# A streaming encoder layer on eight cores: rotation ahead of a strip's attention, scans and turns behind it, u projected ahead of q, k and v

## The chip, the cores and the metric

One Trainium2 chip; the kernel runs on all 8 cores, each with its own tokens. The time is that of the slowest core, in microseconds (us) on the device. Engines: TensorE (PE) multiplies, VectorE (DVE), ScalarE (ACT) and GpSimd (POOL) work element by element, SyncE (SP) issues DMAs.

## The reference

```
x0 = LayerNorm_in(x)
[q|k|v|u] = x0 @ w_in                                  # 512, 128, 128, 512 wide
A = sliding-window attention(q, k, v)                  # 8 heads, 2 kv heads, chunks of 64, sinks
h_t = a * h_(t-1) + B u_t  (complex, diagonal)         # 32 groups of 16 channels, 64 states each
S = GLU(GELU(Re(C h) + D u))
h = LN1(alpha * x0 + concat(A, S) @ w_out)
y = LN2(alpha * h + SwiGLU(h))                          # inner width 2816
```

4 prompts of 4096 tokens and 32 sample sequences of 64 tokens with cached k, v and states. A core has 2048 prompt tokens (and recomputes the state that enters them from the 2048 tokens ahead) and 256 sample tokens.

## The kernel before

The front part works in strips of 512 tokens (four tiles of 128). Strips 0 to 3 are the tokens ahead: only their u is projected, stacked by DMAs into V (`Vp`), and reduced by `history` to the entering state. Strips 4 to 7 are the core's own prompt tokens, strip 8 (`SAMP`, two tiles) its sample tokens. Then all engines meet at a barrier, and the feed-forward network (`_ffn`) runs in three parts.

A strip s above 4 runs so. TensorE: `attention(s)` (scores, values, and between them the four tiles of `mix(s-1, m)`, the output projection of the strip before), `states(s)` (B u of whole chunks of 8 steps, into the four PSUM banks BIG, which scores use too), the projections of strip s+1, `ssm_out(s)` (convolution within chunks with Kst, and C times the rotated states Hb), `glu(s, half)`. VectorE: `z1` (mix plus residual), `norm` (softmax division), LN1 statistics; then `rotate(s)` (four products of BIG with cosine and sine tables into M and G, then two sums), `scan_half` and `turn_half` twice (scan over chunks, rotation back, Hb), `carry`, `y_skip`, statistics of input strip s+2, `cat_ssm`, `ln0_means(s+2)`. GpSimd: `ln0_apply(s+1)`, the reciprocal roots of LN1, the weight casts listed in `CASTS` (DMAs that turn a piece of w_down into bf16), `residual(s)` (normalise, scale and shift the input tile again, three passes per tile), the roots of input strip s+2. SyncE: stores of h transposed (`store_hT`) and of z1, loads of x and xr, `stack_u(s+1)`.

The order on each engine is the program's order, written out by hand. PSUM tiles come from two lists: `TP_SEQ` (transposes, two banks TP) and `ACC_SEQ` (everything else, two banks ACC); a tile may be taken when the one two places ahead of it is evacuated, and counters of both lists (`wait_acc_written`, `wait_acc_free`) are what other engines wait on. GpSimd's lines that matter:

```
CASTS = {4: ((2, (5, 0)), (3, (5, 2)), (4, (5, 3)), (5, (5, 8))), 5: ((8, (6, 4)), (9, (6, 7))),
         6: ((10, (7, 4)),)}
...
    for k, key in CASTS.get(s, ()):
        cast(k, ("proj",) + key)        # waits until that projection group is written
    ...
    residual(s)                         # waits for h_rdy, the end of turn_half(s, 1)
    ...
    if s + 2 < NSTRIP:
        ln0(s + 2)
```

Here (6, 4) is group 4 of strip 6: groups 0 to 3 are u, 4 to 7 q, 8 k and 9 v. `ust` is one buffer for the u of strips 0 to 3, `Vo` one stacked V for strips 4 to 8, `hTb` (in the memory of M and G) holds h transposed until it is stored.

## Time and profile before

| what | value |
|---|---|
| median of 3 runs (lowest to highest) | 1071.68 us (1071.12 to 1072.07) |
| the profiled execution | 1072.43 us, span of the slowest core 1070.8 us |
| spans of the 8 cores | 1062.9 to 1070.8 us |
| PE busy, share of the span | 865.8 us, 81% |
| DVE | 543.8 us, 51% |
| ACT | 370.3 us, 35% |
| POOL | 347.7 us, 32% |

The span goes from the first to the last instruction of a core; the execution takes 1.6 us more. Busy times are sums over the whole span, so they say nothing of which wait ends last in a stage.

### The profile page before, as it was taken

Reading aid. Unit: us, or ns where it says so; the run is one execution under the profiler, and the core shown is the slowest. Engines: PE = TensorE matmul, PEld = TensorE weight load, DVE = VectorE, ACT = ScalarE, POOL = GpSimd, SP = SyncE. Lnnn points to the kernel's source line nnn. Section 1 sums busy time; section 2 is a strip of 40 time slices with the busy share of each in tenths; the row PEclk is TensorE's granted clock in tenths of the full one; section 3 lists DMA queues with packets and bytes.
Section 4 is the critical chain, followed back from the end, with each engine's and each line's share of the span. In section 5 each row is a group of like instructions: output and inputs, shape, how many; then the busy total and the mean of one; then the engine's idle time right before and its main releaser. Section 6 shows DMA issues by size and latency. Waiting matters only on the chain. (4 is left out here: it accounts for less than half of the span.)

```text
span 1070.8 us, 20296 instructions; the slowest of 8 cores (1062.9 to 1070.8 us)
## 1 busy us (share of the span) xinstructions
PE 865.8 (81%) x7400; PEld 487.8 (46%) x7400; DVE 543.8 (51%) x967; ACT 370.3 (35%) x590; POOL 347.7 (32%) x303
## 2 busy tenths in 40 slices
PE   1547864776778778466759999999999999999997
PEld 1224533333434435433426555445665445666543
DVE  7987984564955856727322232452223363223355
ACT  5546342453556556344231231212122122113120
POOL 2569103083092171260400114331005142002243
PEclk9967896888879889887779999999999999999999
DMA  8745526904713503216649995118854324856021
GB/s 243 170 90 142 130 41 125 189 23 99 181 47 130 139 20 128 82 26 181 174 136 231 235 208 100 66 52 200 173 100 78 81 79 129 158 90 118 1 79 79
DMA packets 52592, 127.30 MB, mean 119 GB/s; under 512 B 9360, under 2 KB 25488, under 8 KB 52496
## 3 DMA queue, kind: packets, MB, share of 16 engines
q0 software_dynamic: 16592, 45.91, 26.7%
q1 hardware_dynamic: 35904, 80.09, 22.8%
q8 instruction: 62, 1.02, 0.4%
q14 instruction: 34, 0.28, 0.1%
HBM read 143.10 MB, written 30.10 MB: 162 GB/s over the span
## 5 line engine op out<-in xcount | busy, mean ns | idle before, releaser
L1904 PE MATMUL BIG<-d_hT,d_wgu 128*128 128x256 bf16 (+1 forms) x1376 | 233.6, 328 | 6.7 <-DVE d_actT L2007 6.7
L1904 PEld LDWEIGHTS BIG<-d_hT,d_wgu 128*128 128x128 bf16 x1376 | 135.6, 99 | 97.7 <-issue 8.7
L1916 PE MATMUL d_down<-d_wdn,d_actT 128*128 128x512 bf16 x792 | 171.4, 379 | 0.0
L2007 DVE TENSOR_TENSOR d_actT<-BIG,d_sgq 128x512 bf16<-128x512 f32 (+1 forms) x88 | 49.0, 558 | 170.3 <-PE BIG L1904 157.9
L1916 PEld LDWEIGHTS d_down<-d_wdn,d_actT 128*128 128x128 bf16 x792 | 77.5, 98 | 92.8
L1904 PE MATMUL ACC<-d_hT,d_wgu 128*128 128x256 bf16 (+1 forms) x688 | 118.0, 325 | 0.5 <-DVE d_actT L2007 0.5
L2032 POOL DMA_DIRECT2D d_wgu<-w_gate_up x62 | 33.2, 535 | 256.1 <-PE BIG L1904 177.3
L574 PE MATMUL ACC<-tT,w_inb 128*128 128x512 bf16 (+1 forms) x288 | 81.0, 439 | 26.2 <-DMA w_inb<-w_in 6.8
L1935 ACT ACTIVATE d_sgq<-BIG 128x512 bf16<-128x512 f32 (+1 forms) x88 | 43.1, 490 | 169.6 <-PE BIG L1904 161.7
L556 PE MATMUL TP<-identb,xb 128*128 128x128 bf16 x416 | 40.4, 259 | 75.4 <-ACT xb L921 38.6
L1904 PEld LDWEIGHTS ACC<-d_hT,d_wgu 128*128 128x128 bf16 x688 | 67.3, 98 | 44.8 <-issue 1.0
L784 PE MATMUL ACC<-w_outb,catT 128*128 128x512 bf16 x288 | 68.5, 394 | 6.9 <-DVE Atok L1510 4.4
L1947 ACT ACTIVATE d_z<-d_z,d_nmr,d_rstd 128x1024 f32<-128x1024 f32 x17 | 21.1, 1241 | 148.0 <-DVE d_nmr L1980 148.0
L556 PEld LDWEIGHTS TP<-identb,xb 128*128 128x128 bf16 x416 | 32.2, 117 | 80.6 <-issue 80.2
L950 ACT ACTIVATE tT<-TP,consts_t 128x512 bf16<-128x512 bf16 (+1 forms) x88 | 57.4, 744 | 25.6 <-PE TP L556 25.6
L2007 DVE TENSOR_TENSOR d_actT<-ACC,d_sgq 128x512 bf16<-128x512 f32 (+1 forms) x44 | 24.5, 558 | 77.4 <-PE ACC L1904 76.8
L574 PEld LDWEIGHTS ACC<-tT,w_inb 128*128 128x128 bf16 x288 | 30.3, 111 | 67.5 <-issue 51.4
L1968 DVE TENSOR_TENSOR d_z<-d_down,d_r1q 128x512 f32<-128x512 f32 x36 | 24.8, 688 | 57.4 <-PE d_down L1916 56.9
L1637 POOL TENSOR_TENSOR rstd<-rstd,mhalf 128x2 f32<-128x2 f32 x26 | 18.1, 702 | 107.6 <-DVE rstd L1193 107.6
L2060 POOL TENSOR_TENSOR d_yo<-d_z,d_G 128x1024 f32<-128x1024 f32 x17 | 40.0, 2353 | 30.5 <-ACT d_z L1947 30.5
L1935 ACT ACTIVATE d_sgq<-ACC 128x512 bf16<-128x512 f32 (+1 forms) x44 | 21.6, 490 | 81.7 <-PE ACC L1904 80.6
L2038 POOL TENSOR_TENSOR d_r1q<-d_r1q,d_B 128x1024 f32<-128x1024 f32 x18 | 46.2, 2583 | 7.7 <-DVE d_r1q L1959 7.6
(207 smaller groups left out, 1279.4 us busy)
## 6 DMA issues: line engine op xcount, KB each, us to landing
d_wgu<-w_gate_up POOLq DMA_DIRECT2D x66, 512.0 KB, 7.0
z_sc<-xr SPq DMA_DIRECT2D x18, 512.0 KB, 5.7
d_r1q<-z_sc SPq DMA_DIRECT2D x18, 512.0 KB, 11.6
xt<-xprev SPq DMA_DIRECT2D x16, 512.0 KB, 9.6
xt<-xmain SPq DMA_DIRECT2D x16, 512.0 KB, 6.9
xr<-xmain SPq DMA_DIRECT2D x16, 512.0 KB, 12.1
y_main<-d_yo SPq DMA_DIRECT2D x16, 512.0 KB, 2.6
wdn_bf<-w_down POOLq DMA_DIRECT2D x11, 512.0 KB, 9.5
```

Source lines behind the costliest of these rows:

```text
L556: ins = pe.transpose(out=bank[:, k2 * 512 + m * 128:k2 * 512 + (m + 1) * 128], in_=xb[:, m, kt * 128:(kt + 1) * 128], identity=identb[:])
L574: ins = pe.matmul(bank[:, 0:W], lhsT=w_inb[:, kt, c0:c0 + 128], rhs=tT[:, kt, 0:W], start=st, stop=sp_)
L784: ins = pe.matmul(out, lhsT=catT[:, kt, m * 128:(m + 1) * 128], rhs=w_outb[:, kt, h * 512:(h + 1) * 512], start=kt == 0, stop=kt == KT - 1)
L950: ins = act.activation(out=dst[:, kt, 0:WID[s]], in_=bank[:, k2 * 512:k2 * 512 + WID[s]], func=AF.Identity, scale=gcol[:, gi, kt:kt + 1], ...
L1904: ins = pe.matmul(gu_bank(u, g)[:, 0:cn], lhsT=wgu[b][:, kt, g * 128:(g + 1) * 128], rhs=hT[p % 2][:, kt, c0:c0 + cn], start=kt == 0, stop ...
L1916: ins = pe.matmul(dnb[h][:], lhsT=actT[:, j, n * 128:(n + 1) * 128], rhs=wdn[:, j, h * 512:(h + 1) * 512], start=j == 0, stop=j == NJ - 1)
L1935: act.activation(out=sgq[u % 2][:, 0:cn], in_=gu_bank(u, 0)[:, 0:cn], func=AF.Silu).then_inc(si, 1)
L1968: dv.tensor_tensor(out=z2[m][:, h * 512:(h + 1) * 512], in0=dnb[h][:], in1=r1q[n % 4][:, h * 512:(h + 1) * 512], op=ALU.add).then_inc(za, 1)
L2007: dv.tensor_tensor(out=actT[:, j, c0:c0 + cn], in0=gu_bank(u, 1)[:, 0:cn], in1=sgq[u % 2][:, 0:cn], op=ALU.mult).then_inc(am, 1)
L2032: pl.dma_start(out=wgu[b][:].rearrange("p a b -> p (a b)"), in_=dr["w_gu"][q % NJ]).then_inc(w_in[b], 16)
L2038: pl.tensor_tensor(out=r1q[n % 4][:], in0=r1q[n % 4][:], in1=B1[:], op=ALU.add).then_inc(r_b, 1)
L2060: pl.tensor_tensor(out=yo[m][:], in0=z2[m][:], in1=G2[:], op=ALU.mult).then_inc(y_m, 1)
```

## The change

In strips 5 to 8 TensorE issues `states(s)` and the first mix tile ahead of the scores, VectorE the four products of `rotate(s)` ahead of everything else of the strip, and the sums (`rotate_sums`) behind the first `z1`; scores wait until BIG has been read (`s_fr` one higher). The other three mix tiles move up by one place. Scans and turns follow the attention directly. Behind the attention TensorE projects the four groups of u first; q, k and v come beside and behind the GLU (`BESIDE_GLU`). V is stacked in two alternating buffers, and u of strips 0 to 3 alternates between `ust` and the second of them. `hTb` is gone: h is turned into `tT`, and the evacuation of the next strip's x into `tT` waits for the store. In the prologue history rounds start earlier, `conv_tables` is cut in two, the LN0 statistics of strip 5 stand between history rounds, and GpSimd applies them ahead of the w_out load. The dynamic DMA scratch is 4096 bytes instead of 8192, and the first part of `_ffn`'s memory that is kept free is 4 KB larger. `CASTS` is the same.

```diff
-U_GROUPS, Q_GROUPS, KV_GROUPS = [0, 1, 2, 3], [4, 5, 6, 7], [8, 9]
+U_GROUPS = [0, 1, 2, 3]
+BESIDE_GLU = ((4, 5), (6,), (7, 8, 9))
 
 
...
+    ACC_SEQ += [(("mix", _s - 1, 0, h), "dve") for h in range(2)]
     for _m in range(4):
-        if _s > 4:
-            ACC_SEQ += [(("mix", _s - 1, _m, h), "dve") for h in range(2)]
+        if _m < 3:
+            ACC_SEQ += [(("mix", _s - 1, _m + 1, h), "dve") for h in range(2)]
         if _m < TILES[_s]:
             ACC_SEQ += [(("pv", _s, _m, kv), "dve") for kv in range(2)]
     if _s + 1 < NSTRIP:
+        ACC_SEQ += [(("proj", _s + 1, n), "act") for n in U_GROUPS]
+    ACC_SEQ += [(("ssm", _s, c), "dve") for c in range(4)]
+    if _s + 1 < NSTRIP:
         ACC_SEQ += [(k, "act") for k in kvo_first(_s + 1)]
-        ACC_SEQ += [(("proj", _s + 1, n), "act") for n in Q_GROUPS + KV_GROUPS]
-        ACC_SEQ += [(k, "act") for k in kvo_last(_s + 1)]
-        ACC_SEQ += [(("proj", _s + 1, 0), "act")]
-    ACC_SEQ += [(("ssm", _s, c), "dve") for c in range(4)]
     for _h in range(2):
         if _s + 1 < NSTRIP:
-            ACC_SEQ += [(("proj", _s + 1, U_GROUPS[1 + _h]), "act")]
+            ACC_SEQ += [(("proj", _s + 1, n), "act") for n in BESIDE_GLU[_h]]
         ACC_SEQ += [(("glu", _s, c), "act") for c in (2 * _h, 2 * _h + 1)]
     if _s + 1 < NSTRIP:
-        ACC_SEQ += [(("proj", _s + 1, U_GROUPS[3]), "act")]
+        ACC_SEQ += [(("proj", _s + 1, n), "act") for n in BESIDE_GLU[2]]
+        ACC_SEQ += [(k, "act") for k in kvo_last(_s + 1)]
 ACC_SEQ += [(("mix", SAMP, _m, h), "dve") for _m in range(2) for h in range(2)]
 ACC_AT = {k: n for n, (k, _) in enumerate(ACC_SEQ)}
...
 def build_nc():
-    nc = bass.Bass("TRN2", target_bir_lowering=False, dynamic_dma_scratch_size=8192)
+    nc = bass.Bass("TRN2", target_bir_lowering=False, dynamic_dma_scratch_size=4096)
     with ExitStack() as top:
...
+        Vo = [sb("Vo%d" % i, [128, 4, 4, 2 * NC], BF16) for i in range(2)]
         cosT = sb("cosT", [128, 16, NC + 1], F32)
...
             eng.wait_ge(acc_act if ACC_ENG[n] == "act" else acc_dve, ACC_FREE[n])
+
+        def last_proj(s):
+
+            if s >= NPREV + 2:
+                return (kvo_last(s) or [("proj", s, 9)])[0]
+            return ("proj", s, {NPREV - 1: 5, NPREV: 9, NPREV + 1: 7}.get(s, 3))
 
...
+            return Vo[s % 2][:] if is_out(s) else Vp[:, s]
+
+        def u_rows(s):
+
+            if is_out(s):
+                return u2[s % 2][:]
+            return Vo[1][:] if s % 2 else ust
 
         def by_phase(ap):
...
-                    if s > NPREV:
-                        sp.wait_ge(acc_mm, ACC_AT[("ssm", s - 1, 3)] + 1)
-                    src = u2[s % 2][:] if is_out(s) else ust
+                    if s > NPREV + 1:
+                        sp.wait_ge(acc_mm, ACC_AT[("ssm", s - 2, 3)] + 1)
+                    src = u_rows(s)
...
                     sp.wait_ge(tp_ev, TP_AT[("h", s, 3)] + 1)
                     c0 = row0(s) * 128
-                    sp.dma_start(out=dr["hT"][:, :, c0:c0 + WID[s]], in_=h_turned(s)[:, :, 0:WID[s]]).then_inc(hT_o, 16)
+                    sp.dma_start(out=dr["hT"][:, :, c0:c0 + WID[s]], in_=tT[:, :, 0:WID[s]]).then_inc(hT_o, 16)
 
                 def store_z1(s):
...
                     if s + 2 < NSTRIP:
-                        sp.wait_ge(s_mm, s - NPREV + 1)
                         for m in range(TILES[s + 2]):
                             load_x(4 * (s + 2) + m)
...
-                        pe.wait_ge(v_in, 256 * (s + 1))
+                        pe.wait_ge(v_in[s % 2], 256 * (s // 2 + 1))
                         if s > NPREV:
-                            pe.wait_ge(at_ex, 2 * (row0(s) + TILES[s]))
+                            pe.wait_ge(at_ex, 2 * row0(s))
                         else:
                             pe.wait_ge(hh_fr, 16)
...
                     P = row0(s) + m
                     if m == 0:
-                        pe.wait_ge(s_fr, max(1, s - NPREV))
+                        pe.wait_ge(s_fr, s - NPREV + 1)
                         if b == 0:
                             for n in range(4, 10):
...
                     if s == NPREV:
                         proj(s + 1, FILL[0])
+                    else:
+                        states(s)
+                        mix(s - 1, 0)
                     scores(s, 0, 0)
                     scores(s, 0, 1)
                     for m in range(4):
-                        if s > NPREV:
-                            mix(s - 1, m)
-                        elif m > 0:
+                        if s > NPREV and m < 3:
+                            mix(s - 1, m + 1)
+                        elif s == NPREV and m > 0:
                             proj(s + 1, FILL[m])
                         if m + 1 < TILES[s]:
                             scores(s, m + 1, 0)
@@ -827,7 +839,8 @@
                         if m == 2 and NPREV < s < SAMP:
                             transposes("x", s + 1, (0,))
                     if NPREV < s < SAMP:
-                        transposes("x", s + 1, (1, 2))
+                        transposes("x", s + 1, (1, 2, 3))
+                        attn_tr(s, 3)
 
...
-                transposes("x", 3)
+                transposes("x", 3, (0, 1))
+                history(0)
+                transposes("x", 3, (2,))
+                history(1)
+                transposes("x", 3, (3,))
                 for n in range(4):
                     proj(3, (n,))
-                    if n > 0:
-                        history(n - 1)
+                    history(2 + n)
                 proj(3, (4, 5))
-                history(3)
                 transposes("x", 4, (0, 1))
-                history(4)
+                history(6)
                 transposes("x", 4, (2,))
-                history(5)
+                history(7)
                 transposes("x", 4, (3,))
-                history(6)
-                proj(4, (0,))
-                history(7)
-                for n in range(1, 4):
+                proj(4, (0, 1))
+                history(8)
+                for n in (2, 3):
                     proj(4, (n,))
                     history(7 + n)
-                conv_tables()
+                conv_tables(range(4))
                 history(11)
-                for n in range(4, 8):
+                conv_tables(range(4, 8))
+                history(12)
+                for n in range(4, 7):
                     proj(4, (n,))
-                    history(8 + n)
-                proj(4, (8, 9))
+                    history(9 + n)
+                proj(4, (7, 8, 9))
                 states_turning(4, 5)
                 attention(NPREV)
...
-                        transposes("x", s + 1, (3,))
-                    states(s, (1, 2, 3))
-                    if s + 1 < NSTRIP:
-                        attn_tr(s, 3)
-                        kv_out(s + 1, kvo_first(s + 1))
-                        proj(s + 1, Q_GROUPS + KV_GROUPS)
-                        kv_out(s + 1, kvo_last(s + 1))
-                        proj(s + 1, U_GROUPS[:1])
+                        proj(s + 1, U_GROUPS)
                     else:
                         transposes("h", s - 1)
                     ssm_out(s)
+                    if s + 1 < NSTRIP:
+                        kv_out(s + 1, kvo_first(s + 1))
                     for half in range(2):
                         if s + 1 < NSTRIP:
-                            proj(s + 1, U_GROUPS[1 + half:2 + half])
+                            proj(s + 1, BESIDE_GLU[half])
                         else:
                             ffn_early(0, half)
                         glu(s, half)
                     if s + 1 < NSTRIP:
-                        proj(s + 1, U_GROUPS[3:])
+                        proj(s + 1, BESIDE_GLU[2])
+                        kv_out(s + 1, kvo_last(s + 1))
                 ffn_early(1, 0)
                 ffn_early(1, 1)
...
+                            wait_acc_written(act, last_proj(s - 1))
+                        if s > NPREV + 2:
+                            act.wait_ge(hT_o, 16 * (s - NPREV - 2))
                     elif s < SAMP - 1:
-                        act.wait_ge(y_g, 4 * (s + 2 - NPREV))
-                    elif s == SAMP - 1:
-                        wait_acc_written(act, ("proj", SAMP, 3))
+                        wait_acc_written(act, last_proj(s + 2))
                     else:
                         act.wait_ge(hT_o, 16 * (s - NPREV))
...
-                        ev_proj(s + 1, 0)
+                        ev_proj(s + 1, 2)
+                        ev_proj(s + 1, 3)
                     else:
                         ln1(s - 1, range(4))
                         ev_tT("h", s - 1)
                     gelus(s)
+                    if s + 1 < NSTRIP:
+                        ev_kvo(kvo_first(s + 1))
                     for half in range(2):
                         if s + 1 < NSTRIP:
-                            ev_proj(s + 1, 1 + half)
+                            for n in BESIDE_GLU[half]:
+                                ev_proj(s + 1, n)
                         sigmoids(s, half)
                     if s + 1 < NSTRIP:
-                        ev_proj(s + 1, 3)
+                        for n in BESIDE_GLU[2]:
+                            ev_proj(s + 1, n)
+                        ev_kvo(kvo_last(s + 1))
                 ln1(SAMP, range(2))
                 ev_tT("h", SAMP)
...
                     own.settle()
-                    if s > NPREV + 1:
-                        dv.wait_ge(hT_o, 16 * (s - NPREV - 1))
+                    if s > NPREV:
+                        dv.wait_ge(cat_d, 4 * (s - NPREV))
                     for comp in range(2):
                         own.did(dv.tensor_copy(out=mslot(M, comp)[:, :, 0], in_=Hc[:, comp]))
                     dv.wait_ge(s_mm, s - NPREV + 1)
@@ -1333,6 +1344,9 @@
                                 ins.then_inc(s_fr, 1)
                             else:
                                 own.did(ins)
+
+                def rotate_sums(s):
+
                     own.settle()
                     dv.wait_ge(s_fr, s - NPREV + 1)
...
+                def recur_samp():
+
+                    s = SAMP
                     own.settle()
                     dv.wait_ge(s_fr, s - NPREV + 1)
...
                     history(h)
+                    if h == 9:
+                        ln0_stats(5)
+                    if h == 10:
+                        ln0_means(5)
                 history_end()
-                ln0(5)
                 rotate(4)
+                rotate_sums(4)
                 norm(4, 0)
                 scan_half(0)
...
 
                 for s in range(NPREV + 1, NSTRIP):
+                    if s < SAMP:
+                        rotate(s)
+                    else:
+                        states_samp()
+                    z1(s - 1, 0)
+                    if s < SAMP:
+                        rotate_sums(s)
                     for m in range(4):
-                        if s > NPREV:
-                            z1(s - 1, m)
+                        if m < 3:
+                            z1(s - 1, m + 1)
                         if m < TILES[s]:
                             norm(s, m)
-                        if s > NPREV and m % 2 == 1:
-                            ln1_stats(s - 1, m - 1)
-                    if s > NPREV:
-                        ln1_means(s - 1)
+                        if m % 2 == 0:
+                            ln1_stats(s - 1, m)
+                        if m == 3:
+                            ln1_means(s - 1)
                     if s < SAMP:
-                        rotate(s)
                         for half in range(2):
                             scan_half(half)
                             turn_half(s, half)
                         carry(s)
                     else:
-                        states_samp()
+                        recur_samp()
                     y_skip(s)
                     if s + 2 < NSTRIP:
...
 
-                    wait_acc_written(pl, ("proj", SAMP, 3))
+                    wait_acc_written(pl, ("kvo", 2))
                     pl.dma_start(out=wgu[b][:].rearrange("p a b -> p (a b)"), in_=dr["w_gu"][b]).then_inc(w_in[b], 16)
 
...
-                cast(1, ("proj", 4, 1))
                 pl.wait_ge(g_cm, 2)
                 pl.dma_start(out=w_glub[:], in_=dr["w_glu"].rearrange("(k p) c -> p k c", p=128)).then_inc(wo_in, 16)
+                cast(1, ("proj", 4, 1))
+                ln0(5)
+                ln0_apply(5)
                 wait_acc_written(pl, ("kmm", 7))
                 pl.wait_ge(hh_end, 2)
                 for h in range(2):
                     pl.dma_start(out=w_outb[:, 4 * h:4 * h + 4, :], in_=w_out_v[:, 4 * h:4 * h + 4, :]).then_inc(wo_in, 16)
-                ln0(5)
-                pl.wait_ge(ln0_rs, 12)
                 for i in range(2):
                     for b, rows, cols in ((0, slice(0, 64), slice(64, 128)), (1, slice(64, 128), slice(0, 64))):
                         pl.memset(PT[i][rows, b, :, :, cols], 0.0).then_inc(pz0, 1)
                         pl.wait_ge(pz0, 2 * i + b + 1)
-                ln0_apply(5)
                 for s in range(NPREV, NSTRIP):
                     if NPREV < s < SAMP:
...
         gq = [BIG[:, i, :] for i in range(4)] + [ACC[i][:] for i in range(2)]
-        sb("head", [128, 2048], F32)
+        sb("head", [128, 3072], F32)
         B2 = sb("B2", [128, D], F32)
         G1 = sb("G1", [128, D], F32)
```

## Rows read from the trace of the kernel before

**Rows 1.** Windows by stage: us; busy us (instructions) of PE, PEld, DVE, ACT, POOL; TensorE clock; DMA.

```profile
236.50:314.70 78.20, 56.85 (x762) 30.85 (x764) 51.16 (x93) 34.95 (x55) 33.05 (x25) 0.85 0.45 109
...
461.90:520.00 58.10, 32.33 (x662) 20.73 (x662) 29.93 (x71) 25.10 (x35) 20.64 (x16) 0.72 0.50 150
...
550.00:1070.00 520.00, 508.61 (x2856) 280.34 (x2856) 183.42 (x295) 108.76 (x170) 129.98 (x115) 0.99 0.55 122
```

**Rows 2.** Waits of TensorE between 230 and 550 us: us in total, times, longest.

```profile
PE ACC L724 <- DVE xr L1538: 13.1, 7, 4.8
...
PE ACC L747 <- DVE y L1519: 12.6, 3, 6.0
...
PE ACC L758 <- DVE Hb L1412: 6.5, 3, 4.6
...
PE ACC L758 <- DVE Hb L1480: 3.8, 1, 3.8
```

**Rows 3.** Timeline of GpSimd: start us, us, instruction, count, idle time before it.

```profile
169.06 4.73 POOL L1654 TENSOR_SCALAR xb<-xt,rstd,nmr 128x1024 bf16<-128x1024 f32 x4 [0.31 <-POOL PT L1752]
...
216.04 1.22 POOL L1663 TENSOR_SCALAR xr<-xr,rstd,nmr 128x1024 f32<-128x1024 f32 x1 [7.80 <-DVE Hb L1412]
...
280.62 0.52 POOL L1625 DMA_DIRECT2D wdn_bf<-w_down  x1 [4.86 <-PE ACC L578]
...
294.98 1.20 POOL L1663 TENSOR_SCALAR xr<-xr,rstd,nmr 128x1024 f32<-128x1024 f32 x1 [13.84 <-DMA xr<-xmain]
...
320.38 1.38 POOL L1637 TENSOR_TENSOR rstd<-rstd,mhalf 128x2 f32<-128x2 f32 x2
...
371.11 1.22 POOL L1663 TENSOR_SCALAR xr<-xr,rstd,nmr 128x1024 f32<-128x1024 f32 x1 [18.13 <-DVE Hb L1412]
...
446.56 1.23 POOL L1663 TENSOR_SCALAR xr<-xr,rstd,nmr 128x1024 f32<-128x1024 f32 x1 [21.03 <-DVE Hb L1412]
```

**Rows 4.** Timeline of VectorE, same columns.

```profile
106.87 1.42 DVE L1360 TENSOR_TENSOR M<-BIG,a_T 128x256 f32<-128x256 f32 x4 [4.93 <-PE BIG L675]
...
153.14 1.22 DVE L1369 TENSOR_REDUCE a_Rh<-M 128x8 f32<-128x1024 f32 x1
...
273.25 2.35 DVE L1328 TENSOR_TENSOR M<-BIG,cosT 128x1024 f32<-128x1024 f32 x2
...
277.96 2.36 DVE L1172 TENSOR_TENSOR M<-M,G 128x1024 f32<-128x1024 f32 x2
...
292.31 1.29 DVE L1412 TENSOR_TENSOR Hb<-M,G 128x512 bf16<-128x512 f32 x2
...
321.86 0.16 DVE L1198 SCALAR_TENSOR_TENSOR nmr<-mv,rstd 128x2 f32<-128x2 f32 x1 [0.50 <-POOL rstd L1637]
...
502.55 1.29 DVE L1172 TENSOR_TENSOR M<-M,G 128x512 f32<-128x512 f32 x2
...
510.65 1.29 DVE L1480 TENSOR_TENSOR Hb<-M,G 128x512 bf16<-128x512 f32 x2 [0.17 <-DVE G L1172]
```

**Rows 5.** Timeline of TensorE, same columns.

```profile
61.99 6.19 PE L574 MATMUL ACC<-tT,w_inb 128*128 128x512 bf16 x16 [6.45 <-ACT ustB L968]
...
174.05 1.86 PE L556 MATMUL TP<-identb,xb 128*128 128x128 bf16 x16 [21.98 <-POOL xb L1654]
...
246.03 0.21 PE L724 MATMUL ACC<-vt,PT 128*128 128x65 bf16 x1 [4.80 <-DVE xr L1538]
...
248.54 5.08 PE L784 MATMUL ACC<-w_outb,catT 128*128 128x512 bf16 x16 [1.32 <-DVE Atok L1510]
...
302.12 3.60 PE L574 MATMUL ACC<-tT,w_inb 128*128 128x512 bf16 x8
```

**Rows 6.** Timeline of ScalarE, same columns.

```profile
61.20 1.20 ACT L968 CAST ustB<-ACC 128x256 bf16<-128x256 f32 x4 [11.12 <-DMA a_Vp<-ustB]
```

**Rows 7.** A window of five us with its DMA rate, and the landings of the xr loads.

```profile
335.00:340.00 5.00, 4.45 (x43) 2.27 (x42) 3.77 (x10) 3.01 (x6) 4.31 (x5) 1.00 0.67 241
...
DMA to landing us min/median/max: 4.8/9.9/23.1
```

More of the change, by code:

```diff
@@ L318, in _front @@
             y32 = [skips.enter_context(nc.sbuf_tensor("y32_%d" % i, [128, 512], F32)) for i in range(4)]
-        hTb = sb("hTb", [128, KT, 512], BF16)
-        sb("MG_rest", [128, 576], F32)
+        hold = sb("MG_rest", [128, 2624], F32)
         p_ssm, p_bc, p_cn, p_g = sem("ld_ssm"), sem("ld_bc"), sem("ld_const"), sem("ld_gain")
@@ L332, in _front @@
         d_xb, g_b0, d_bm, g_cm = sem("pool_xb"), sem("pool_zeros"), sem("dve_bm"), sem("pool_cmod")
-        v_in, p_b0 = sem("ld_V"), sem("ld_bias0")
+        v_in, p_b0 = [sem("ld_V%d" % i) for i in range(2)], sem("ld_bias0")
         d_own = sem("dve_own")
@@ L623, in state_tables, with conv_tables @@
                         ins.then_inc(tp_mm, 1)
-                def conv_tables():
+                def conv_tables(groups):
                     pe.wait_ge(g_cm, 2)
@@ L628, in conv_tables @@
                     pe.wait_ge(g_b0, 1)
-                    for g in range(8):
+                    for g in groups:
                         bank = take_acc(("kmm", g))
@@ L668, in history @@
                     if h % 8 == 0:
-                        pe.wait_ge(v_in, 256 * (2 * ph + 2))
+                        pe.wait_ge(v_in[0], 256 * (ph + 1))
+                        pe.wait_ge(v_in[1], 256 * (ph + 1))
                     if h >= 2:
@@ L883, in _ @@
                     attention(s)
-                    states(s, (0,))
                     if s + 1 < NSTRIP:
-                        transposes("x", s + 1, (3,))
-                    states(s, (1, 2, 3))
-                    if s + 1 < NSTRIP:
-                        attn_tr(s, 3)
-                        kv_out(s + 1, kvo_first(s + 1))
-                        proj(s + 1, Q_GROUPS + KV_GROUPS)
-                        kv_out(s + 1, kvo_last(s + 1))
-                        proj(s + 1, U_GROUPS[:1])
+                        proj(s + 1, U_GROUPS)
                     else:
@@ L932, in ev_tT @@
                 def ev_tT(kind, s, groups=range(4)):
-                    gi, dst = (0, tT) if kind == "x" else (2, h_turned(s))
+                    gi = 0 if kind == "x" else 2
+                    dst = tT
                     if kind == "x":
@@ L1142, in _ @@
                         ev_attn(s, 3)
-                        ev_kvo(kvo_first(s + 1))
-                        ev_proj(s + 1, 4)
                         ln1(s - 1, (0, 1))
-                        ev_proj(s + 1, 5)
-                        ev_proj(s + 1, 6)
+                        ev_proj(s + 1, 0)
+                        ev_proj(s + 1, 1)
                         ln1(s - 1, (2, 3))
-                        for n in (7, 8, 9):
-                            ev_proj(s + 1, n)
-                        ev_kvo(kvo_last(s + 1))
-                        ev_proj(s + 1, 0)
+                        ev_proj(s + 1, 2)
+                        ev_proj(s + 1, 3)
                     else:
```

21 lines of the change are left out of this document (7 added, 14 removed).

## Prediction

> **What bounds the kernel now.** I read the windows by stage first [rows 1]. From 550 us on TensorE is busy in 508.61 of 520 us at a granted clock of 0.99. That part is the feed-forward network; the change does not touch its order, so I carry it over unchanged. Whatever is won or lost lies in the first 550 us. There the four strips 5 to 8 keep TensorE busy in only 56.85 of 78.2 us (strip 5) and 32.33 of 58.1 us (strip 8), with strips 6 and 7 in between.
>
> Second, who waited for whom [rows 2]. TensorE waited 13.1 us for VectorE's residual sum (L1538), 12.6 us for the skip term of the state-space output (L1519), 6.5 and 3.8 us for the rotated states Hb. These look like VectorE waits, so I followed them on the other engines.
>
> Third, GpSimd's and VectorE's order [rows 3, 4]. GpSimd's `residual(s)` starts when the strip's second half scan is done, at 216.0, 294.98, 371.11 and 446.56 us, and takes 25.4 us (294.98 to 320.38): four tiles of three passes. Behind it stand the reciprocal roots of input strip s+2. VectorE waits for them in `ln0_means` (the multiply at 321.86), and everything of the next strip is queued behind that. So the loop that sets the strip's length is: scan done, residual, root, means, attention, rotation, scan. That loop, not TensorE, gives 79.0, 76.1 and 75.5 us from residual to residual.
>
> Fourth, the prologue [rows 5]. TensorE waits 6.45 us for the buffer of u (ScalarE waits 11.12 us for the stacking DMAs [rows 6]) and 21.98 us for strip 5's normalised input, which GpSimd does only at 169.06, behind the whole history.
>
> **The prologue part of the change.** All ends are measured against the same events of before.
> u of odd strips goes to a second buffer: the 6.45 us go, ScalarE's four normalisations behind them start at 61.8 instead of 69.3 (their means are there at 61.75), so the transposes of strip 2 come 7.7 us earlier. VectorE is then held by its C product until 98.4, 8.5 us before the first history product stands at 106.87 [rows 4]; its sixteen rounds of 2.91 us run from there. Strip 5's statistics, 6.2 us, move in between them; a gap of 1.1 us in the middle goes. The history ends 8.5 − 6.2 + 1.1 = 3.4 us earlier: last reduction at 151.0, the end of `history_end` at 155.4 instead of 158.6. Strip 5's input is now ready at 142, while the last history round and the k, v, q projections keep TensorE until 150.3. ScalarE then scales two gain rows (3.4 us) before it evacuates strip 5's transposes, 154.3 to 160.2 instead of 175.2 to 181.0. The 21.98 us wait is gone and strip 4 starts 20.9 us earlier. Lower bound: 15 us, if ScalarE and the history slip by the 6 us of the moved statistics; upper bound: 22 us, the wait itself. I take 20.9. The w_out load is issued three microseconds earlier and needed 21 us earlier, with some 30 us left, so it stays hidden.
>
> **The strips, step by step.** Strip 4 keeps its order: its means are at 245.3 − 20.9 = 224.4. Now `rotate(5)` comes next on VectorE, the copies and four products, 4.8 us (as 273.1 to 277.9 [rows 4]), last product at 229.2. TensorE's first scores wait for it, since both use BIG. Its states (2.2 us) and first mix tile (3.6 us) lie in front, under GpSimd's residual; then it idles 8 us.
>
> *A*, from the last product to the end of the third tile's values: before, 246.03 to 261.3, 15.3 us, and 15.4 us in strip 6. Ahead of it now stand scores and one mix tile at the lower clock, 6.8 us with the 5.08 us of the row at 248.54 [rows 5]; in strip 5 the cold start is then over (−2). The values' first row is 246.03 [rows 5]. A is 20.0 us in strip 5, 22.4 in strip 6, 22.0 in strip 7. The sums (2.36 us, row 277.96) lie under that mix tile.
> *B*, on to the end of the scans: norm 1.5, statistics 3.05, norm 1.6, means 0.3, scans and turns 13.2 (280.42 to 293.6): 19.7 us. Before it was 32.4 us, since the fourth mix tile and the 7.2 us rotation stood there.
> *C*, from there to the last state-space output: 8.5, 7.1 and 6.6 us before; I take 7.8 and 7.4. The four u projections (7 us) lie under B, even behind the hT store (below).
> *D*, the projections behind it: (·,4) is written 3.4 us later (the cold row at 302.12), (·,7) 14.2 us later: the 12.6 us from 302.12 to 314.7 hold three projections and the two GLU halves, and there are four now, less an overlap.
>
> Now the step that decides. The weight-cast DMAs of GpSimd keep their keys: in strip 5 it waits for projections (6,4) and (6,7) and in strip 6 for (7,4), in the program ahead of `residual`. Before, the later of the two casts of strip 5 was issued at 280.62 [rows 3], 13 us ahead of the scan's end, and it cost nothing. Now they come behind the state-space output and, for (6,7), behind both GLU halves. No row shows residual held by a cast; bounds are nothing (if it could pass) and the full lateness. The program has one stream per engine, so I take the full one.
>
> - Strip 5: 229.2 + A 20.0 + B 19.7 = 268.9 (scan done, 293.6 before); + C 7.8 + D 14.2 = 290.9. Residual starts at 291.5 (294.98 before); + 25.4 + roots 1.4 + means 0.2 + rotation 4.8 = 323.3 last product of strip 6.
> - Strip 6: + 22.4 + 19.7 = 365.4 scan done; + C 7.4 + 3.4 = 376.2; residual at 376.8 (371.11 before, so 5.7 later); + 25.4 + 0.7 + 0.2 + 4.8 = 407.9.
> - Strip 7: no cast. + 22.0 + 19.7 = 449.6, scan done, 3.3 later than before (446.3). So the prologue's 20.9 us are eaten by the casts and by the rotation in front.
>
> Strip 8: its exponentials wait for a memset behind residual(7), + 3.3, or for TensorE's own path with the scores behind the rotation, + 3.9. Only two mix tiles instead of three are left behind them, − 3.6; the mix tile at the lower clock (4.96 us) was a third of them, − 1.3; the sample strip's rotation (3.6 us) lies in front, and behind the last means only sums, scans and turns remain (502.55 to 511.93 [rows 4]), − 3.6. Together − 4.6. The early feed-forward matmuls then catch up with the eight loads of hT0, issued behind the hT store, + 1.5. Sum − 3.1 us.
>
> Of the step that decides, the Trainium skill says (PSUM — Partial Sum Buffer, section Engine vs sequencer instructions) that GpSimd's queue is strictly first in, first out. It speaks against this change: by it residual stands behind the casts, 1068.6 us, and without it the first rival's 1044 us would hold. No row of the trace of before shows a cast that held residual.
>
> **Edits costed at nothing.** Waits on two V semaphores instead of one; the stacking of u ten microseconds earlier, under B and C (if uncovered, 12 us once a strip); w_gate_up loads on another key; the smaller DMA scratch and the moved addresses (a GpSimd issue took 0.5 us with the next one never queued behind a full ring in these strips; if an issue had to wait for a landing, 6 to 10 us a time, it would show in the second half, where one load per 11.8 us leaves room). hT's store: tT is now shared, so ScalarE's evacuation of x(s+1) waits for the 1 MB store. At the 241 GB/s of its window [rows 7] that is 4.4 us and some 2 to land, and it puts the evacuation 2 to 3 us back, under B, which leaves about 1 us.
>
> **Against the time.** The profiled execution took 1072.43 us with a span of 1070.8; the median of the runs is 1071.68, 0.75 less. 1072.4 − 3.1 = 1069.3, less 0.75: 1068.6 us.
>
> **Rivals.**
> 1. The casts do not hold residual. Then it starts in strip 5 when its input has landed, about 277 (the 13.84 us DMA wait [rows 3] shows that this load is late too), and the scan of strip 7 is done 26 us earlier than in my sum; 1044 with 2 us for TensorE becoming the bound. For it: only that such a wait was never binding. Against: the order of the program. 0.07.
> 2. Slower: the hT store. If it lands 12 us after its issue instead of 6 (xr loads took up to 23.1 us to land [rows 7]), the evacuation, the u projections and the state-space output of strips 6 and 7 move 5 and 4 us: + 9, 1077.6. It decides against the change from about 9 us on. 0.13.
> 3. The prologue gives only 16 us, by ScalarE's and GpSimd's order: + 5, 1073.5. 0.17.
> 4. TensorE stays at its lower clock longer behind the new idle stretches (8, 23 and 12 us ahead of scores), 3 us a strip: 1077. 0.13.
> My forecast: 0.50.
>
> **Numbers.** 0.2% is 2.1 us, about what a measurement of this kernel can tell. Faster holds rival 1 and most of my forecast (it reaches 1064 to 1073): 0.55. Same: 0.17, between 1069.6 and 1073.8. Slower: 0.28, from rivals 2 to 4. The range from 1058 to 1079 leaves out rival 1 and the case that two of the others add up. My forecast's own range is 1064 to 1073.
>
> **What would show it.** Right: no 22 us wait ahead of strip 5's transposes and strip 4's scores near 165; the cast of strip 5 on GpSimd waiting for (6,7) until about 291 and that of strip 6 for (7,4) until about 376; TensorE idle some 20 us ahead of the first scores of strip 6, ended by a product out of BIG; the rotation of the sample strip ahead of its scores. Wrong: residual(5) starting near 270 to 280, a strip 4 that starts later than 170, or ScalarE waiting for the hT DMA for more than 4 us.

## The result and the profile after

The changed kernel takes 1109.72 us (1108.25 to 1111.39, four runs) where the kernel before took 1071.88 us beside it: a ratio of 1.0347, 95% interval 1.0318 to 1.0375. The forecast was 1068.6 us with a range from 1058 to 1079. It is slower by 37.8 us, and 41 us above the forecast. Every ratio and every time given here leaves out executions in which one half of the chip ran at a lower clock.

The spans and clocks of three cores in the profiled execution after:

```profile
core 0: 1087.8 us, clock 0.918
...
core 4: 1109.5 us, clock 0.889
core 5: 1100.8 us, clock 0.885
```

The rows below are of core 4, the slowest, unless the text says otherwise. Line numbers have moved: `cast` is L1653, the residual's first pass L1691, the products of `rotate` L1339, `load_xr` L449, `store_cache_rows` L474 to L479, `ssm_out`'s product with Hb L767.

GpSimd's timeline, to be held against [rows 3]:

```profile
198.48 1.22 POOL L1691 TENSOR_SCALAR xr<-xr,rstd,nmr 128x1024 f32<-128x1024 f32 x1 [7.89 <-DVE Hb L1426]
...
290.13 0.60 POOL L1653 DMA_DIRECT2D wdn_bf<-w_down  x1 [28.09 <-PE ACC L586]
...
302.31 0.52 POOL L1653 DMA_DIRECT2D wdn_bf<-w_down  x1 [11.58 <-PE ACC L586]
302.86 1.19 POOL L1691 TENSOR_SCALAR xr<-xr,rstd,nmr 128x1024 f32<-128x1024 f32 x1
...
390.61 0.62 POOL L1653 DMA_DIRECT2D wdn_bf<-w_down  x1 [28.52 <-PE ACC L586]
391.28 1.19 POOL L1691 TENSOR_SCALAR xr<-xr,rstd,nmr 128x1024 f32<-128x1024 f32 x1
...
481.43 1.20 POOL L1691 TENSOR_SCALAR xr<-xr,rstd,nmr 128x1024 f32<-128x1024 f32 x1 [30.78 <-DMA xr<-xmain]
```

There are three held residuals here, and the prediction has two. In strips 5 and 6 the residual follows directly on a cast that TensorE's projections released (L586), as foreseen. In strip 7 no cast stands in front, yet the residual starts at 481.43 and waited for its own input. VectorE's timeline has the last Hb of the three strips, so that the hold can be read off:

```profile
274.59 1.30 DVE L1426 TENSOR_TENSOR Hb<-M,G 128x512 bf16<-128x512 f32 x2
...
374.62 1.29 DVE L1426 TENSOR_TENSOR Hb<-M,G 128x512 bf16<-128x512 f32 x2
...
463.19 1.29 DVE L1426 TENSOR_TENSOR Hb<-M,G 128x512 bf16<-128x512 f32 x2
```

From the end of those rows the residual is held 27.0, 15.4 and 16.9 us. Why the input of strip 7 is late stands in SyncE's waits between 400 and 560 us (total, times, longest) and in its timeline:

```profile
SPq L474 <- ACT kvo L990: 25.9, 1, 25.9
```

```profile
443.20 4.35 SPq L471 DMA_DIRECT2D z_sc<-xr  x4
473.54 0.52 SPq L477 DMA_DIRECT2D kwin_s<-kvo  x1
...
476.12 2.29 SPq L449 DMA_DIRECT2D xr<-xmain  x4
478.56 11.02 SPq L459 DMA_DIRECT2D Vo<-u  x16
```

In SyncE's program `store_cache_rows(0)` stands ahead of `load_xr(7)`, before the change as after it. It waits until ScalarE has copied kvo 1 out of its bank, and the change moved that matmul (`kv_out`) from behind the attention to behind the state-space output. Before, the load was issued at 428.35, 18 us ahead of the residual that needs it:

```profile
428.35 3.62 SPq L440 DMA_DIRECT2D xr<-xmain  x4
```

ScalarE's row after:

```profile
473.10 0.37 ACT L990 COPY kvo<-ACC 128x256 f32<-128x256 f32 x1 [0.38 <-PE ACC L611]
```

So SyncE stood for 25.9 us with the load of the residual's input and the stacking of u(8) behind it. The store itself is four small DMAs.

TensorE's waits between 60 and 560 us, to be held against [rows 2]:

```profile
PE BIG L709 <- DVE G L1339: 41.2, 3, 22.8
PE ACC L767 <- issue: 27.9, 9, 6.3
...
PE BIG L665 <- DMA Vo<-u: 6.3, 1, 6.3
```

The wait put down to "issue" was there before too, and shorter:

```profile
PE ACC L758 <- issue: 15.2, 8, 3.7
```

The waits for the residual sum, the skip term and Hb (13.1, 12.6, 6.5 us) are nearly gone, as the change would have it. In their place stand 41.2 us ahead of the scores, for the rotation's products, and 12.7 us more of "issue" inside the state-space output (27.9 for 15.2), time in which TensorE waited for nothing that the profile shows.

### The profile page after: what moved, and what is told of

The parts are those of the page before. It is cut to its first block and busy times, and to the rows that moved or that the text cites. A ratio compares the mean times of both kernels' runs of the same rounds, so it can differ in the third digit from the quotient of the medians.

```text
span 1109.5 us, 20294 instructions; the slowest of 8 cores (1087.8 to 1109.5 us)
## 1 busy us (share of the span) xinstructions
PE 882.1 (80%) x7400; PEld 490.7 (44%) x7400; DVE 536.1 (48%) x967; ACT 371.0 (33%) x590; POOL 349.8 (32%) x303
## 5 line engine op out<-in xcount | busy, mean ns | idle before, releaser
L564 PE MATMUL TP<-identb,xb 128*128 128x128 bf16 x416 | 38.5, 254 | 65.9 <-ACT xb L932 41.7
L793 PE MATMUL ACC<-w_outb,catT 128*128 128x512 bf16 x288 | 76.1, 426 | 3.2 <-DVE Atok L1528 3.2
L962 ACT ACTIVATE tT<-TP,consts_t 128x512 bf16<-128x512 bf16 (+1 forms) x112 | 74.0, 748 | 11.0 <-PE TP L564 10.1
L564 PEld LDWEIGHTS TP<-identb,xb 128*128 128x128 bf16 x416 | 30.9, 114 | 71.7 <-issue 71.3
L709 PE MATMUL BIG<-qT,kT 64*128 64x512 bf16 x68 | 13.1, 458 | 50.3 <-DVE G L1339 41.2
L1682 POOL TENSOR_SCALAR xb<-xt,rstd,nmr 128x1024 bf16<-128x1024 f32 x22 | 37.7, 1725 | 48.6 <-PE TP L564 46.5
```

Source lines behind the costliest of these rows:

```text
L564: ins = pe.transpose(out=bank[:, k2 * 512 + m * 128:k2 * 512 + (m + 1) * 128], in_=xb[:, m, kt * 128:(kt + 1) * 128], identity=identb[:])
L793: ins = pe.matmul(out, lhsT=catT[:, kt, m * 128:(m + 1) * 128], rhs=w_outb[:, kt, h * 512:(h + 1) * 512], start=kt == 0, stop=kt == KT - 1)
L962: ins = act.activation(out=dst[:, kt, 0:WID[s]], in_=bank[:, k2 * 512:k2 * 512 + WID[s]], func=AF.Identity, scale=gcol[:, gi, kt:kt + 1], ...
L1682: pl.tensor_scalar(out=xb[:, m, :], in0=x_tile(t)[0][:], scalar1=rstd0[:, t:t + 1], scalar2=nmr0[:, t:t + 1], op0=ALU.mult, op1=ALU.add).t ...
```

## The experiments

Fourteen runs of twelve kernels. Each ratio is to the kernel before, run beside it on the same chip.

**e1_casts.** The casts' keys alone.

```diff
-5: ((8, (6, 4)), (9, (6, 7))), 6: ((10, (7, 4)),)
+5: ((8, (6, 0)), (9, (6, 3))), 6: ((10, (7, 0)),)
```

> The kernel after with one edit: the weight-cast DMAs of strips 5 and 6 wait for projections (6,0), (6,3) and (7,0) again, which lie ahead of the scan's end, instead of (6,4), (6,7) and (7,4). Theory (casts held the residual): residual(5) starts within 2 us of its scan's end, near 277 instead of 302.9, residual(6) near 350 instead of 391.3, the wait of residual(7) for xr stays at 25 to 30 us; time 1109.7 - 37 = about 1073 (1067 to 1080). Rival (the loss is TensorE's lower clock, or the queue of SP alone): residual moves, but TensorE is then late instead, and the time stays above 1095.

Ratio 1.0061 (1.0045 to 1.0077), 1078.66 us: 31 us of the 38 are back. GpSimd's timeline of e1:

```profile
277.73 1.19 POOL L1691 TENSOR_SCALAR xr<-xr,rstd,nmr 128x1024 f32<-128x1024 f32 x1 [0.92 <-DVE Hb L1426]
...
354.25 1.22 POOL L1691 TENSOR_SCALAR xr<-xr,rstd,nmr 128x1024 f32<-128x1024 f32 x1 [5.03 <-DVE Hb L1426]
...
454.26 1.20 POOL L1691 TENSOR_SCALAR xr<-xr,rstd,nmr 128x1024 f32<-128x1024 f32 x1 [32.72 <-DMA xr<-xmain]
```

The first two now wait for the scan, the third still for its input. The casts held the residual.

**e2_cache_rows.** SyncE's order alone.

```diff
-                    if s == SAMP - 1:
-                        store_cache_rows(0)
                     load_xr(s)
...
                     if s == SAMP - 1:
+                        store_cache_rows(0)
                         store_cache_rows(1)
```

> The kernel after with one edit: on SyncE, the store of the first sample cache rows stands behind load_xr(7) and stack_u(8) instead of in front of them. Theory (that store, which waits for kvo 1 behind the state-space output, held residual(7) and the stacking of u(8)): residual(7) starts within 2 us of its scan's end, at 465 to 467 instead of 481.4; the wait for V in states(8) goes; time 1109.7 - 17 = about 1093 (1088 to 1097). Rival (the xr load is late for another reason, or TensorE is the bound by then): under 5 us, 1105 or more.

Ratio 1.0226 (1.0204 to 1.0247), 1096.76 us: 13 us. Residual(7) in e2 is released by the scan, and with the casts left in place residual(6) starts at 390.99, as it did after:

```profile
464.50 1.23 POOL L1690 TENSOR_SCALAR xr<-xr,rstd,nmr 128x1024 f32<-128x1024 f32 x1 [14.07 <-DVE Hb L1425]
```

**e3_both.** Both edits.

> The kernel after with both edits: casts on early keys and the cache rows behind load_xr(7) and stack_u(8). Theory (the two holds are the whole loss, and they add): no residual waits more than 2 us behind its scan; 1109.7 - 37 - 17 = 1056, and with TensorE as the bound of strips 6 and 7 between 1050 and 1062, under the kernel before. Rival (the rest of the loss is the rotation in front of attention and the lower clock): it stays at 1070 or above.

Ratio 0.9932 (0.9910 to 0.9955), 1065.64 us. The two gains, 31 and 13 us, add to the 44 that both gave. But it stops 10 us short of the 1056 expected: something else is left. The residuals start at 279.24, 355.93 and 434.97 us, and TensorE now waits only 2.2 us ahead of the scores of strip 6 and 2.1 us in strip 7, but still 9.2 us in strip 5.

**e4_both_roots.** In addition, `ln0(s + 2)` (the reciprocal roots) between the second and third tile of the residual.

```diff
+                        if m == 1 and s + 2 < NSTRIP:
+                            ln0(s + 2)
...
-                    if s + 2 < NSTRIP:
-                        ln0(s + 2)
```

> Both edits, and the reciprocal roots of input strip s+2 stand between the second and the third tile of the residual instead of behind the fourth. If the residual's end still releases the rotation, the first scores of strips 6 and 7 come up to 12 us earlier each, 1056 - 15 = 1040; if TensorE's own work up to states is the bound by then, as the sum says (ready at about 312 against 308.5 for the last product), it gains 0 to 5 us: 1053.

Ratio 0.9879 (0.9856 to 0.9901), 1060.65 us: 5 us against e3, more than nothing and much less than 12 a strip. TensorE, which had only some 2 us of wait left ahead of the scores of strips 6 and 7, is close to being the bound there.

**e5_casts_behind and e6_stack_later.** What fills the state-space output's "issue" time? Both start from e4. e5 takes the casts of strips 5 and 6 out of `CASTS` and issues them behind the residual; e6 holds the stacking of u(s+1) back.

```diff
+                    if s == NPREV + 1:
+                        cast(8, ("proj", 6, 6))
+                        cast(9, ("proj", 6, 7))
+                    if s == NPREV + 2:
+                        cast(10, ("proj", 7, 6))
```

```diff
-                    if s > NPREV + 1:
-                        sp.wait_ge(acc_mm, ACC_AT[("ssm", s - 2, 3)] + 1)
+                    if s > NPREV:
+                        sp.wait_ge(acc_mm, ACC_AT[("ssm", s - 1, 3)] + 1)
```

> The kernel e4_both_roots with the three casts of strips 5 and 6 issued behind the residual instead of ahead of it. Theory (TensorE's idle time inside the state-space output, ended by nothing that the profile shows, comes from the DMA engines being full, as its instructions come over the same engines): with 1 MB less moving around 265 to 283 us, the gaps of 6.2 and 2.7 us in strip 5 shrink to some 3 us together, strip 6's likewise, and the time falls by 4 to 8 us, to about 1055. Rival (the gaps belong to the short matmuls themselves): gaps and time within 2 us of e4's 1060.7.

> The kernel e4_both_roots with the stacking of u(s+1) held until the state-space output of strip s is done. Same theory: the 16 stacking DMAs, issued over 12 us right beside the state-space output, leave it, the gaps shrink to about half, and the states of the next strip still find V landed (297 against 305): 4 to 8 us faster, about 1055. Rival one (the gaps belong to the matmuls): no change of the gaps, 1060. Rival two: V is now late for the states, a wait of 5 us or more stands there, and the time rises.

e5: ratio 0.9841 (0.9824 to 0.9857), 1055.61 us, some 4 us under e4. e6: 0.9893 (0.9871 to 0.9915), no gain on e4. TensorE in strip 5 on core 0 of e4, and the window of its first gap (us; busy us and instructions by engine; clock; share of the DMA engines; GB/s):

```profile
275.32 0.69 PE L766 MATMUL ACC<-Hb,Cmod 128*32 128x64 bf16 x37 [5.92 <-issue]
...
280.52 0.29 PE L766 MATMUL ACC<-Hb,Cmod 128*32 128x64 bf16 x6 [2.93 <-issue]
```

```profile
269.40:275.32 5.92, 0.01 (x2) 0.00 (x1) 1.34 (x3) 1.91 (x2) 5.57 (x4) 0.84 0.95 231
```

The same place on core 0 of e5:

```profile
270.67 0.46 PE L766 MATMUL ACC<-Hb,Cmod 128*32 128x64 bf16 x37 [2.80 <-issue]
...
274.40 0.29 PE L766 MATMUL ACC<-Hb,Cmod 128*32 128x64 bf16 x6 [2.12 <-issue]
```

```profile
267.87:270.67 2.80, 0.00 (x1) 0.00 (x0) 0.99 (x3) 1.54 (x2) 2.45 (x2) 1.00 0.48 165
```

The gap stands at the same instruction in both (37 of the 64 products are left), and the next one 127 products later (these 37, the next tile's 32 with Kst and 58 with Hb). In strips 6 to 8 of the kernel after it is again 127 from one gap to the next. So it belongs to a place in the program. On core 0 it takes 5.9 us with the DMA engines at a share of 0.95, and 2.8 us with a share of 0.48. On cores 2, 4 and 6 it also got shorter, from 5.9, 5.3 and 6.2 us in e4 to 3.1, 3.2 and 4.5 in e5. The casts, DRAM to DRAM, lengthened this gap; the stacking did not, since e6 has it at 5.1 us on core 0, with a share of 1.07 from casts and loads.

The sum of the gaps hardly fell, though. From 60 to 530 us TensorE waited 30.9 us so on core 0 in e4 and in e5 alike, and 35.2 and 32.9 us on the mean of the cores: the first gap of strip 8 went from 3.8 to 6.7 us on core 0. That the 4 us of e5 come from the shorter gap is therefore not shown. The profile of e4 has queues of kind "instruction" that moved some 40 KB between 270 and 280 us on the same engines. That TensorE's instructions came late over them fits the gaps, but no run here shows which instruction waited for which packet.

**e7_prologue_alone.** The kernel before with the prologue's part: `u_rows` (odd early strips through `Vo`), two V semaphores, the history's order, strip 5's statistics and input early.

> The kernel before with the prologue's part of the change alone (u rows of odd early strips in a second buffer, the history's order, strip 5's statistics and input early), strip loop and scratch as before. Theory (the prologue gave 17.6 us by the start of residual(4), 198.5 against 216.0, and the strip loop of before has no wait that eats it): 1071.7 - 17.6 = about 1054 (1051 to 1058). Rival (something in the strips is bound by another clock, as DMA traffic or TensorE's clock, and eats it): 1062 or more.

Ratio 0.9862 (0.9847 to 0.9877), 1057.80 us: a gain of 14.9 us, at the edge of what was expected.

**e8_roots_on_before.** The roots' edit of e4 on the kernel before.

> The kernel before with the reciprocal roots of input strip s+2 moved between the second and third tile of the residual. Theory (the loop residual, root, means, attention sets the strip): each of strips 5, 6 and 7 starts its attention on VectorE up to 12 us earlier, until the residual sum of the third and fourth tile (which adds onto the residual's output) waits for GpSimd instead; 3 to 8 us a strip, 1055 (1048 to 1064). Rival (mix and z1 need the residual's last tile anyway): within 3 us of 1071.7.

Ratio 0.9887 (0.9864 to 0.9910), 1060.5 us: 12 us, for two moved instructions a strip.

**e12_scratch.** The kernel before with `dynamic_dma_scratch_size=4096`.

> The kernel before with the DMA scratch of 4096 instead of 8192 bytes and nothing else. Forecast: nothing, 1072.7 within 1 us, since GpSimd's issues took 0.5 us in both kernels. Rival (an issue waits for a ring's room, 6 to 10 us a time): it shows in the second half, where one weight load is issued per 11.8 us, as GpSimd issues above 0.6 us, and the time rises by 2 us or more.

Ratio 1.0005 (0.9994 to 1.0015): nothing.

**e9, e10, e11.** What each strip order is worth once mended. e9 is the old loop with the prologue and the roots; e10 the new loop with e5 and e6 together; e11 is e9 with late casts.

> The kernel before, its strip loop in its old order, with the prologue's part of the change and the roots of input strip s+2 in the middle of the residual. If the two gains add (14.9 us and 10.5 us, one outside and one inside the strips): 1072.7 - 25.4 = 1047 (1043 to 1052). If DMA traffic or TensorE takes over as the bound: 1055 or more, no better than the prologue alone by over 3 us.

> The kernel e5_casts_behind (changed loop, both holds mended, roots in the middle, casts behind the residual) with the stacking of u(s+1) also held until the state-space output is done. If a full set of DMA engines lengthens TensorE's gaps in the state-space output and a short gap remains in any case: the gaps of strip 5 fall from 3.2 (2.8) us to no less than 2 us, and the time by 0 to 3 us, 1055. If the gap is fetch alone with no floor: the gaps go, 1048.

> The kernel e9_prologue_roots with the casts of strips 5 and 6 behind the residual. Against e5_casts_behind (1056.3 on 1072.7), which differs from it in the strip loop's order alone (and the shared tT, the second V and the scratch that go with it), it prices that order. If the new order is worth what it was drawn for (no rotation between attention and scan), e5 is level or faster: e11 at 1056 or more. If the rotation in front, which makes TensorE wait for VectorE ahead of its first scores, costs as much as it saves: e11 at 1043 to 1050.

Ratios 0.9817 (0.9749 to 0.9886), 0.9794 (0.9760 to 0.9828), 0.9896 (0.9852 to 0.9940). These are too wide to rank the two orders, so the first two ran again side by side as e13 and e14. e11 was not repeated and stays open.

> The same kernel as e9_prologue_roots (old strip order, the prologue's part, roots in the middle), beside its opposite number. If the new order is a gain of its own, this one is slower than e14_new_loop by 3 us or more. If the new order is worth nothing or costs, it is level or faster: about 1048.

> The same kernel as e10_new_loop_late_dmas (changed strip order with both holds mended, roots in the middle, casts and stacking late). If the new order is a gain of its own: 1045 or less, 3 us or more under e13_old_loop. If it is worth nothing by itself: 1048 to 1054.

e13, the old order: 0.9811 (0.9797 to 0.9824), 1052.4 us. e14, the new order: 0.9814 (0.9795 to 0.9833), 1052.27 us. There is no difference between these two kernels. Neither reached the 1047 us that e9 was expected to take: the prologue's 14.9 us and the roots' 12 us gave 20 together and not 27.

The two differ in more than the order, as e14 also has the late casts and the late stacking. With the casts ahead of the residual in both, e4 (0.9879, 0.9856 to 0.9901) stands against e13 (0.9811, 0.9797 to 0.9824): there the new order, with what goes with it (the second V, the shared tT, the scratch), costs some 7 us, and the later DMAs win them back. What later casts do to the old order would be e11.

TensorE's waits between 60 and 530 us show what was exchanged, here on core 6 of e13 and core 2 of e14, the slowest of each. e13:

```profile
PE ACC L766 <- issue: 22.3, 8, 7.0
...
PE ACC L755 <- DVE y L1528: 12.8, 3, 6.0
...
PE ACC L766 <- DVE Hb L1421: 6.5, 3, 4.6
```

e14:

```profile
PE ACC L766 <- issue: 35.0, 10, 6.4
...
PE BIG L708 <- DVE G L1338: 6.6, 3, 2.4
```

On the mean of the eight cores the new order takes away 19 us of waits for y and Hb in the state-space output and gets 11 us more of "issue" in the same place, and 7 us ahead of the scores: 18 back. These are three kinds of wait of many. The waits for ScalarE's tT, for one, went from 8.5 to 15.5 us between the two cores shown, and 6.2 us for the exponentials of strip 8 went away.

## Why the prediction was wrong

The step that failed is the one on strip 7: "No cast. + 22.0 + 19.7 = 449.6, scan done", with the residual taken to start there at once. It was wrong twice: the scan ended 14.9 us later, at 464.5, and the residual then waited 16.9 us for an input behind `store_cache_rows(0)`, a wait that the sum has nowhere. The 14.9 us are terms that were mis-sized, and so are the last 10 us behind them. Taken by steps:

- **The edits costed at nothing.** I listed the moved stacking of u and let `kv_out`'s move pass. Each queue with a wait on what was moved had to be gone through. One wait in SyncE's order, for kvo 1, was moved from in front of to behind the state-space output, and two loads were queued behind it. Mended, it gives back 13 us (e2, and again from e1 to e3). This was no rival. The scratch was rightly costed at nothing (e12).
- **The casts.** Right in mechanism and nearly in size. Cast (6,7) was issued at 302.3, forecast 290.9, and (7,4) at 390.6, forecast 376.2; the residuals followed at once. The gap between forecast and first rival says 25 us; e1 gave 31. Rival 1 is refuted. The Trainium skill's rule cited with it, PSUM — Partial Sum Buffer, section Engine vs sequencer instructions, agrees with the trace: residual(5) at 302.86 starts 0.03 us behind the end of the cast of 302.31.
- **The prologue.** The 22 us wait went, but the gain was mis-sized: residual(4) starts at 198.48 instead of 216.04, 17.6 us and not 20.9, and e7 gives 14.9 at the end. Strip 4's first scores came at 169.40, forecast near 165. The first history product came at 100.50, not 98.4, and the last reduction ended at 155.6, not 151.0: of these 4.6 us 2.1 lie ahead of the history, and 2.5 are what the statistics between its rounds and its new order cost beyond the 6.2 less 1.1 us I allowed. Rival 3 (16 us) was the better size. Why 14.9 of the 17.6 us arrive is not shown; TensorE's "issue" waits in the state-space output are 20.1 to 26.0 us by core in e7, and 12.2 to 15.9 before.
- **Rotation in front, strip 5.** Last product at 234.4 instead of 229.2. 3.3 of it are the prologue's; two tiny copies took 1.2 us each beside GpSimd's input pass (below), about 2 us.
- **A and B.** 41.5, 41.8 and 42.0 us from last product to scan done, forecast 39.7, 42.1 and 41.7. Right but for strip 5. TensorE's idle times ahead of the first scores of strips 5 to 7, forecast 8, 23 and 12 us, are 6.15, 22.84 and 12.20.
- **C and D.** C was mis-sized: from the end of the scan to the end of the state-space output 10.3 and 10.6 us, forecast 7.8 and 7.4. I had taken it from before, less the waits for VectorE, and gave the gaps of "issue" no place; 2.8 and 2.1 us of them stand in strip 5, 2.8 and 2.2 in strip 6. D was 16.1 and 4.1 us, forecast 14.2 and 3.4.
- **The hT store.** Rival 2 is refuted: ScalarE waited 0.51 us and 0.46 us for it in strips 6 and 7, against 2 to 3 forecast.
- **The lower clock.** Rival 4 has a real term, but not where it put it. Windows from 320 to 400 us, core 4 and core 0 after, then core 0 before:

```profile
320.00:400.00 80.00, 52.57 (x667) 26.79 (x668) 44.99 (x86) 39.17 (x62) 23.58 (x18) 0.74 0.32 93
```

```profile
320.00:400.00 80.00, 54.38 (x787) 31.44 (x794) 47.85 (x87) 41.54 (x66) 25.98 (x19) 0.88 0.32 95
```

```profile
320.00:400.00 80.00, 60.46 (x825) 34.67 (x824) 52.20 (x93) 43.84 (x70) 33.13 (x23) 0.88 0.32 96
```

Core 4 was granted 0.74 on the mean of that window, core 0 0.88, though TensorE had stood idle about as long ahead of the scores, 22.84 us on core 4 and 24.58 on core 0. From last product to scan done core 4 took 0.7 to 1.0 us a strip more than core 0 (40.8, 41.0 and 41.0 us there), not 3. Behind the scan the difference is larger: to the last cast it is 26.4 and 14.7 us on core 4, 21.4 and 12.9 on core 0, and there the clocks were these, core 4 first:

```profile
280.00:300.00 20.00, 16.67 (x272) 8.58 (x268) 9.34 (x20) 7.35 (x11) 0.60 (x1) 0.67 0.24 48
```

```profile
280.00:300.00 20.00, 17.16 (x281) 9.73 (x272) 8.95 (x21) 9.33 (x14) 3.92 (x4) 0.96 0.34 61
```

Core 0 ended 21.7 us earlier, 11.2 of them by the start of residual(7). On all eight cores TensorE stood idle 22.8 to 24.7 us ahead of the scores of strip 6, so the holds are the same on every core. Why core 4 was granted less in the same stretch, and how much of the 21.7 us is clock alone, no run separates.

The account on core 4 at the start of residual(7): 481.4 against 449.6 forecast. Of this, 5.2 from the rotation of strip 5, 1.8 from A and B and 4.4 from C and D of that strip, 3.1 net in strip 6 and 0.4 in strip 7 make 14.9 to the scan, and SyncE's queue another 16.9.

The last strip makes up the rest. From the start of residual(7) to the end of the span it is 628.1 us; it was 624.2 before, and the forecast takes 6.4 off that (3.1 in all, with the residual 3.3 late). These 10.3 us and the 31.8 ahead of them are the 42.1 us by which the profiled execution, 1111.4, missed its forecast of 1069.3. The wait of 6.3 us for u(8) is not among them. The scores of the second tile waited, as before, for exponentials behind GpSimd's memset, and came 27.0 us behind the start of residual(7), where it had been 27.7. Before and after:

```profile
474.29 0.61 PE L700 MATMUL BIG<-qT,kT 64*128 64x512 bf16 x2 [6.20 <-ACT PT L1015]
```

```profile
508.44 0.61 PE L709 MATMUL BIG<-qT,kT 64*128 64x512 bf16 x2 [5.80 <-ACT PT L1025]
...
545.73 0.56 PE L767 MATMUL ACC<-Hb,Cmod 128*32 128x32 bf16 x47 [5.38 <-issue]
...
553.94 0.30 PE L767 MATMUL ACC<-Hb,Cmod 128*32 128x32 bf16 x16 [6.33 <-issue]
```

The loss stands in the state-space output of strip 8, which took 16.3 us from the last Hb on instead of 7.9. Its two gaps are the longest of this kind on the core; before, there was one of 3.72 us. Another 3.5 us of "issue" stand ahead of its GLU.

My forecast was near the kernel with the mended queues (1065.6, e3) by accident: it holds a cast stall of 25 us that e3 has not, and lacks the 22 us by which e3 falls short of rival 1's 1044.

## What to carry to other kernels

When a matmul or a copy is moved, list every wait in every queue that names it, and for each what is queued behind that wait; a four-DMA store with no haste held 25.9 us of SyncE. A bookkeeping transfer belongs behind the loads of the critical loop, and an early key on a DMA costs nothing only while it stays ahead of the work queued behind it. Waits that an order takes away may only have covered another limit in the same place: the new order took 19 us of waits away and got 18 back.

## What the runs showed of the hardware

- In the state-space output (64 products of 128x64 in 0.6 to 1.1 us, each with a weight load) TensorE stops at fixed places, 127 products apart, with no release in the profile. Counted on five cores of before, after, e4, e5, e6, e13 and e14, from 1.2 us up: 99 gaps with a DMA share under 0.1 have a median of 1.6 us (1.2 to 3.3), 84 with a share of 0.9 or more one of 5.3 us (1.3 to 7.0). The ranges overlap, so the share is not all of it.
- VectorE's two copies of 16 elements a partition took 2.42 us beside GpSimd's input pass and 0.26 us one strip later, without it:

```profile
227.48 2.42 DVE L1335 COPY M<-Hc 128x16 f32<-128x16 f32 x2
...
329.36 0.26 DVE L1335 COPY M<-Hc 128x16 f32<-128x16 f32 x2
```

```profile
226.31 4.72 POOL L1682 TENSOR_SCALAR xb<-xt,rstd,nmr 128x1024 bf16<-128x1024 f32 x4
```

Each copy took about as long as one of GpSimd's four passes (4.72 / 4 = 1.18 us). The Trainium skill, SBUF — State Buffer, section SBUF: two separate sides, has VectorE and GpSimd share one pair of ports, and its terms call that an exclusive lock held for a whole instruction. The two rows agree with that.
